# Own weights as plain float32 in two column halves, and own chunks moved towards keys and values

## The edit

On "few" cores (`HALVES`) own weights aren't split any more. TensorE multiplies the plain float32 chunk with a plain operand of 64 rows: contraction tile 0 writes rows 0 to 63 of the bank, tile 1 rows 64 to 127, one matmul of 512 columns each; `keep` and `join` add the two as before. The blocks of u take one matmul of 79 rows for a tile. Own operands are no longer kept in two parts, so `turn_lo`, `split_pooled`, the second half of `finish_attention` and the intermediate `hg` fall away. Only KV chunks are cast and subtracted, in rings of 2. The raw ring has 11 places, and 4 more in the space of `w_hi` and `w_lo` when the last KV chunk is used; a load waits for `used` of the chunk that held its place. Input and splits are prepared 5 places ahead instead of 3.

The order: g_attn comes ahead of u. Two own chunks stand behind every KV chunk (64). The 36 that are left up to the pooling map are spread over 44 places (8 places have no chunk). Attention starts 2 places behind the last KV chunk and a unit every 2 places. Sample rows stand first in every operand; xs is now a part of xq. g_pool is kept in 128 rows and goes through the sigmoid in two parts. Core 0 keeps its splits, its ring and its products, and gets the new order, with a unit every 2.5 places.

```diff
-BLOCK_TILES = ([KD] * 2 + [KD] * 2 + [KD] * 8 + [KC] * 4 + [AW // P] * 4 + [KD] * 4
+BLOCK_TILES = ([KD] * 2 + [KD] * 4 + [KD] * 2 + [KD] * 4 + [KC] * 4 + [AW // P] * 4 + [KD] * 4
                + [KD] * (2 * FF // COL) + [FT] * 4)
-B_Q, B_U, B_GATE, B_GATE_POOL, B_POOL, B_ATTN, B_OUT, B_FF = 0, 2, 4, 8, 12, 16, 20, 24
+B_Q, B_GATE, B_U, B_GATE_POOL, B_POOL, B_ATTN, B_OUT, B_FF = 0, 2, 6, 8, 12, 16, 20, 24
...
+BESIDE = [2] * (4 * KV_CHUNKS)
+PAUSED = 44
 STREAM = [c for n, chunk in enumerate(KV_STREAM) for c in [chunk] + OWN_STREAM[sum(BESIDE[:n]):sum(BESIDE[:n + 1])]]
-STREAM += OWN_STREAM[sum(BESIDE):]
-CHUNKS = len(STREAM)
+SPREAD = OWN_STREAM[sum(BESIDE):OWN_STREAM.index((OWN_B, B_ATTN, 0))]
+for place in range(PAUSED):
+    due = SPREAD[place * len(SPREAD) // PAUSED:(place + 1) * len(SPREAD) // PAUSED]
+    STREAM += due or [(REST, 0, 0)]
+STREAM += OWN_STREAM[OWN_STREAM.index((OWN_B, B_ATTN, 0)):]
+PLACES = len(STREAM)
+CHUNK_AT = [n for n in range(PLACES) if STREAM[n][0] != REST]
...
-RAW, PARTS, AHEAD = 5, 4, 3
+CONST_AT = 3
...
-AT_FIRST = KV_LAST[-1] + 5
-SPLIT_POOLED = FIRST[B_POOL] - 4
+AT_FIRST = KV_LAST[-1] + 2
+SPLIT_POOLED = FIRST[B_POOL] - 2
...
+    def split(s, n):
+        return STREAM[n][0] == KV or (STREAM[n][0] == OWN_B and not s.HALVES)
+
+    def ring(s):
+
+
+        s.SPLIT_AT = [n for n in range(PLACES) if s.split(n)]
+        s.SPLIT = {n: i for i, n in enumerate(s.SPLIT_AT)}
+        extra = 2 * s.PARTS if s.HALVES else 0
+        s.SLOTS = s.RAW + extra
+        holds = {slot: -1 for slot in range(s.RAW)} | {slot: KV_LAST[-1] for slot in range(s.RAW, s.SLOTS)}
+        s.SLOT, s.HELD_BY, s.TIMES, times = {}, {}, {}, [0] * s.SLOTS
+        for n in CHUNK_AT:
+            slot = min(holds, key=lambda k: (holds[k], k))
+            s.SLOT[n], s.HELD_BY[n] = slot, holds[slot]
+            times[slot] += 1
+            s.TIMES[n] = times[slot]
+            holds[slot] = n
...
-ROLES = [Role("few", MANY, FEW, TOKENS, True, 2.3), Role("many", 0, MANY, P, False, 3)]
+ROLES = [Role("few", MANY, FEW, TOKENS, True, 2, 11, 2, 5), Role("many", 0, MANY, P, False, 2.5, 5, 4, 3)]
...
-                    if n >= RAW:
-                        sp.wait_ge(lo_made, n - RAW + 1)
-                        if STREAM[n - RAW][0] == KV:
-
-                            sp.wait_ge(used, n - RAW + 1)
-                    sp.dma_start(mem.raw[n % RAW][:, :, :].rearrange("p k c -> p (k c)"),
-                                 a["weights"][n]).then_inc(loaded[n % RAW], 16)
-
+                    before = s.HELD_BY[n]
+                    if before >= 0 and s.HALVES:
+                        sp.wait_ge(used, DONE[before])
+                    elif before >= 0:
+                        sp.wait_ge(lo_made, s.SPLIT[before] + 1)
+                        if STREAM[before][0] == KV:
+
+                            sp.wait_ge(used, DONE[before])
+                    sp.dma_start(raw(n)[:, :, :].rearrange("p k c -> p (k c)"),
+                                 a["weights"][DONE[n] - 1]).then_inc(loaded[s.SLOT[n]], 16)
...
                 def own_chunk(n):
                     _, i, j = STREAM[n]
-                    pe.wait_ge(lo_made, n + 1)
+                    pe.wait_ge(*(arrived(n) if s.HALVES else (lo_made, s.SPLIT[n] + 1)))
...
-                        if B_U <= i < B_GATE:
-                            mm = products(bank(i)[0:s.URO, :], mem.xo_hi[:, at, 0:s.URO], mem.xo_lo[:, at, 0:s.URO], n, k,
-                                          first, last)
-                        elif s.PAIRED:
-
-                            x = operand(i)[:, at, :]
-                            nc.tensor.matmul(bank(i)[0:part_rows, :], x, mem.w_hi[n % PARTS][:, k, :], start=first, stop=False)
-                            mm = nc.tensor.matmul(bank(i)[0:part_rows, :], x, mem.w_lo[n % PARTS][:, k, :], start=False,
-                                                  stop=last)
+                        if not s.HALVES:
+                            width = s.URO if B_U <= i < B_GATE_POOL else s.ROWS
+                            x_hi, x_lo = ((mem.xb_hi[:, at, 0:width], mem.xb_lo[:, at, 0:width]) if i < B_POOL else
+                                          (operand(i)[:, at, 0:s.ROWS], operand(i)[:, at, s.ROWS:2 * s.ROWS]))
+                            mm = products(bank(i)[0:width, :], x_hi, x_lo, n, k, first, last)
+                        elif B_U <= i < B_GATE_POOL:
+                            mm = nc.tensor.matmul(bank(i)[0:s.URO, :], mem.xq[:, at, :], raw(n)[:, k, :], start=first, stop=last)
                         else:
-                            x_hi, x_lo = ((mem.xo_hi[:, at, 0:s.ROWS], mem.xo_lo[:, at, 0:s.ROWS]) if i < B_POOL else
-                                          (operand(i)[:, at, 0:s.ROWS], operand(i)[:, at, s.ROWS:2 * s.ROWS]))
-                            mm = products(bank(i)[0:s.ROWS, :], x_hi, x_lo, n, k, first, last)
+
+                            mm = nc.tensor.matmul(bank(i)[k * s.ROWS:(k + 1) * s.ROWS, :], operand(i)[:, at, 0:s.ROWS],
+                                                  raw(n)[:, k, :], start=j == 0, stop=kt >= BLOCK_TILES[i] - KC)
...
+                        for h in range(G_PARTS):
+                            gate(mem.gp, mem.gp_in, h)
+                    if 0 < n - s.AT_END <= G_PARTS:
+                        gate(mem.ga, mem.ga_in, n - s.AT_END - 1)
...
+                    if s.HALVES:
+                        nc.vector.tensor_tensor(mem.h_x[:, 4 * m:4 * m + 4, :], src, g, ALU.mult).then_inc(t_made, 1)
+                    else:
+                        nc.vector.tensor_tensor(mem.hg[:, :, :], src, g, ALU.mult).then_inc(scaled, 1)
...
-                    nc.gpsimd.tensor_tensor(mem.xs[:, tiles, :], mem.xb_hi[:, tiles, s.SEQ:s.TOK].bitcast(F32),
-                                            mem.xb_lo[:, tiles, s.SEQ:s.TOK].bitcast(F32), ALU.add).then_inc(xs_made, 1)
-
-                    if s.PAIRED:
-                        for at, x in ((0, mem.xb_hi), (s.ROWS, mem.xb_lo)):
-                            for t0, t1, src in parts[:2]:
-                                op = nc.gpsimd.tensor_copy(mem.xq[:, tiles, at + t0:at + t1],
-                                                           x[:, tiles, src:src + t1 - t0].bitcast(F32))
-                    else:
-                        op = input_of_u(tiles)
-                    op.then_inc(own_made, 1)
+                    nc.gpsimd.tensor_tensor(mem.xq[:, tiles, :], mem.xb_hi[:, tiles, 0:width].bitcast(F32),
+                                            mem.xb_lo[:, tiles, 0:width].bitcast(F32), ALU.add).then_inc(own_made, 1)
...
                 def prepare(n):
                     for i in pieces(n):
                         input_rest(i)
-                    split_lo(n)
+                    if s.split(n):
+                        split_lo(n)
```

More of the change, by code:

```diff
@@ L124, with __init__ @@
 class Role:
-    def __init__(s, name, start, own, seq, paired, every):
-        s.name, s.START, s.OWN, s.SEQ, s.PAIRED = name, start, own, seq, paired
+    def __init__(s, name, start, own, seq, halves, every, raw, parts, ahead):
+        s.name, s.START, s.OWN, s.SEQ = name, start, own, seq
+        s.HALVES = halves
+        s.RAW, s.PARTS, s.AHEAD = raw, parts, ahead
         s.ROWS = s.OWN + NT
@@ L174, in u_rows @@
     def u_rows(s, u):
-        return s.QW if s.kind_of(u) == PROMPT and not s.PAIRED else P
+        return s.QW if s.kind_of(u) == PROMPT and not s.HALVES else P
     def at_step(s, n, lag):
@@ L214, in constants @@
     return c
+SAMPLE_FIRST = True
 def prompt_order(core):
@@ L277, in __init__ @@
-        self.hg, self.silu, self.hid = late[0], late[1:3], late[3:5]
-        if not s.PAIRED:
-            self.xq = None
-        nats, (self.u_nat, self.u_ext, self.win_a, self.win_b, self.wT), (self.pool_x,), self.sq = region(
-            [(f"nat{i}", [P, COL], F32) for i in range(s.NAT)] + [("hsq0", [P, COL], F32), ("hsq1", [P, COL], F32)],
+        gate = [P, D // 2] if s.HALVES else [s.ROWS, D]
+        (self.ga_in,), = region((("ga_in", gate, F32),))
+        if s.HALVES:
+            (self.gp_in,), = region((("gp_in", gate, F32),))
@@ L457, in products @@
                     for i, (x, w) in enumerate(((x_hi, mem.w_hi), (x_lo, mem.w_hi), (x_hi, mem.w_lo))):
[L458 removed]
+                        mm = nc.tensor.matmul(out, x, w[part(n)][:, k, :], start=start and i == 0, stop=stop and i == 2)
                     return mm
@@ L1309, in gpsimd @@
-                pool.wait_ge(total_zeroed, 2)
+                for at in range(0, XS, S_TILE):
+                    nc.gpsimd.tensor_copy(mem.total_s[:, at:at + NT], mem.total[:, 0:NT])
                 for row in range(0, part_rows, s.ROWS):
-                    for t0, t1, at in parts[:2]:
-                        op = nc.gpsimd.tensor_copy(twice[:, row + t0:row + t1], mem.total[:, at:at + t1 - t0])
+                    op = nc.gpsimd.tensor_copy(mem.total_o[:, row:row + s.ROWS], mem.total[:, 0:s.ROWS])
```

(2 more changed lines are left out.)

354 lines of the change are left out of this document (180 added, 174 removed).

## What the kernel has to compute

```
h = rms_norm(x) @ w_in                  # 2048 -> q, k, v (1024 each), u (1024), g_attn, g_pool (2048 each)
q, k = rms_norm per head (16 heads x 64)
a = stick_breaking(q, k, v)             # z = q.k / 8 + bias; log sigmoid(z) + sum of log sigmoid(-z) behind
p = (trailing mean of u, windows 2, 4, 8, 16) - u, one linear map for each of 4 groups, times pool_scale
mixed = sigmoid(g_attn) * (a @ w_attn_proj) + sigmoid(g_pool) * p
x = x + mixed @ w_out
x = x + (silu(gate) * up) @ w_down      # gate, up = rms_norm(x) @ w_gate_up, 5632 each
```

## Where the time went without the edit

| | |
|---|---|
| Median of 3 runs (lowest, highest) | 985.42 us (984.7, 991.61) |
| Profiled execution, span of the slowest core (7) | 979.2 us |
| Spans: core 0; cores 1 to 7 | 857.2; 953.5 to 979.2 us |
| Busy: PE, DVE, ACT, POOL | 769.4, 680.8, 602.4, 185.3 us |
| Bytes moved, mean | 257.36 MB, 263 GB/s |
| Cast L711, subtraction L1006, mean of 444 | 1.046, 1.267 us |
| Load of a 64-column operand, L630, mean | 0.137 us |

### Profiler output for the unedited kernel

How to read it: one execution, slowest core, us unless ns; L and a number is a source line. 1 busy time by engine, 2 the same in 40 slices (tenths; PEclk the granted TensorE clock), 3 DMA queues, 4 the chain that set the end, 5 groups by cost and what they waited for, 6 DMA issues and landing times.

```text
span 979.2 us, 9624 instructions; the slowest of 8 cores (857.2 to 979.2 us)
## 1 busy us (share of the span) xinstructions
PE 769.4 (79%) x3327; PEld 501.2 (51%) x3327; DVE 680.8 (70%) x671; ACT 602.4 (62%) x735; POOL 185.3 (19%) x178
## 2 busy tenths in 40 slices
PE   4999998999985777676677877777777777777775
PEld 3777776777753444354544544444444444444443
DVE  5948356444455787477788887787877777777775
ACT  5645354453456777484667876766766666666664
POOL 5970000006032476337311000000000000000000
PEclk9999999999987999777898999999989989999998
DMA  7844454455559899977799999999999999999995
GB/s 229 244 134 135 129 155 140 165 194 187 194 196 326 291 305 336 306 261 242 234 321 311 307 326 315 312 316 317 306 313 300 309 290 304 314 320 320 316 310 183
DMA packets 71064, 257.36 MB, mean 263 GB/s; under 512 B 8233, under 2 KB 8361, under 8 KB 70880
## 3 DMA queue, kind: packets, MB, share of 16 engines
q1 hardware_dynamic: 66000, 239.19, 75.9%
q0 software_dynamic: 5008, 17.49, 5.3%
HBM read 255.52 MB, written 1.17 MB: 262 GB/s over the span
## 4 chain that ended last, share of the span: by engine, by line
DMA 33%; PE 30%; DVE 16%; ACT 11%; issue 5%; POOL 3%; SPq 0%; ACTq 0%; DVEq 0%; POOLq 0%
DMA few_raw<-weights 31%; PE ps L458 21%; DVE few_w_lo L1006 12%; ACT few_w_hi L711 8%; PE ps L516 4%; PE ps L517 3%; PE ps L485 2%; DMA few_kc<-cache_k,few_index_k 2%; POOL few_ga L1418 1%; POOL few_mp L1421 1%; DMA few_x_raw<-xT 1%; DVE few_sum L1137 1%; DVE few_hid L1191 1%; ACT few_soft L856 1%; ACT few_soft L858 1%
## 5 line engine op out<-in xcount | busy, mean ns | idle before, releaser
L1006 DVE TENSOR_TENSOR few_w_lo<-few_raw,few_w_hi 128x1024 fp32r<-128x1024 f32 x444 | 558.3, 1267 | 258.7 <-ACT few_w_hi L711 254.4
L711 ACT CAST few_w_hi<-few_raw 128x1024 fp32r<-128x1024 f32 x444 | 462.0, 1046 | 305.3 <-DMA few_raw<-weights 236.7
L516 PE MATMUL ps<-few_w_hi,few_h_x 128*128 128x512 f32 x352 | 166.9, 474 | 69.1 <-DVE few_w_lo L1006 67.7
L517 PE MATMUL ps<-few_w_lo,few_h_x 128*128 128x512 f32 x352 | 151.0, 429 | 0.0
L516 PEld LDWEIGHTS ps<-few_w_hi,few_h_x 128*128 128x128 f32 x352 | 73.5, 209 | 139.1 <-DVE few_w_lo L1006 126.7
L458 PE MATMUL ps<-few_w_hi,few_xb_hi 128*128 128x512 f32 x256 | 103.1, 403 | 14.0 <-DVE few_w_lo L1006 14.0
L516 PE MATMUL ps<-few_w_hi,few_act_x 128*128 128x512 f32 x176 | 80.1, 455 | 38.9 <-DVE few_w_lo L1006 36.5
L458 PE MATMUL ps<-few_w_hi,few_xb_lo 128*128 128x512 f32 x256 | 102.2, 399 | 0.0
L458 PE MATMUL ps<-few_w_lo,few_xb_hi 128*128 128x512 f32 x256 | 102.0, 399 | 0.0
L516 PE MATMUL ps<-few_w_hi,few_xq 128*128 128x512 f32 x160 | 77.5, 484 | 9.9 <-DVE few_w_lo L1006 9.9
L517 PEld LDWEIGHTS ps<-few_w_lo,few_h_x 128*128 128x128 f32 x352 | 74.0, 210 | 11.4
(11 more groups left out here) (183 smaller groups left out, 752.6 us busy)
## 6 DMA issues: line engine op xcount, KB each, us to landing
few_raw<-weights SPq DMA_DIRECT2D x444, 512.0 KB, 5.7
few_x_raw<-xT SPq DMA_DIRECT2D x8, 516.0 KB, 8.5
few_psc<-pool_scale SPq DMA_DIRECT2D x1, 512.0 KB, 6.3
few_x_own<-x_own SPq DMA_DIRECT2D x1, 512.0 KB, 7.0
y<-few_y SPq DMA_DIRECT2D x4, 128.0 KB, 4.8
few_const<-const SPq DMA_DIRECT2D x1, 462.5 KB, 13.4
few_kc<-cache_k,few_index_k POOLq DMA_INDIRECT x16, 12.3
few_vc<-cache_v,few_index_v POOLq DMA_INDIRECT x16, 10.2
```

What stands on the lines that cost most here:

```text
L516: nc.tensor.matmul(bank(i)[0:part_rows, :], x, mem.w_hi[n % PARTS][:, k, :], start=first, stop=False)
L517: mm = nc.tensor.matmul(bank(i)[0:part_rows, :], x, mem.w_lo[n % PARTS][:, k, :], start=False, stop=last)
L711: nc.scalar.copy(mem.w_hi[n % PARTS][:, :, :], mem.raw[n % RAW][:, :, :]).then_inc(hi_made, 1)
L1006: nc.vector.tensor_tensor(mem.w_lo[n % PARTS][:, :, :], mem.raw[n % RAW][:, :, :], mem.w_hi[n % PARTS][:, :, :].bitcast(F32), ALU.subtract ...
```

## A guess before measuring

TensorE was taken to bound keys and values, DMA the feed-forward. End of attention 443 (307 + 32 + 104), 496 to the last chunk and 9 of tail give a 948 us span; with 6.2 over it, 954 us, range 920 to 990.

## Timing with the edit

The edit saved 5.3% of the run time.

The changed kernel took 934.48 us (median of 4 runs, 931.59 to 953.51) beside 985.06 us for the kernel before on the same chip (984.4 to 991.61): a ratio of 0.9467 [0.9403, 0.9531]. The profiled execution took 934.92 us with a span of 932.5 on its slowest core, 7. Core 0 has 887.0, so a core with few tokens still sets the end. A second measurement on another chip gave 0.9472 (run 6). In some executions the cores of one die show a lower granted clock and take some per cent longer (run 12: 0.77 to 0.88 and 969 us instead of 929): the ratios, the intervals and the two times each of runs 3 and 12 leave them out, the other medians don't.

A forecast was written before the change was run, and what follows sets the result against it.

The forecast's parts named there:

- rival A: Attention hides better: ten us a pair or less DMA idling, and 1.60 us a chunk: 930 us; chance 0.13.
- T: The instant at which the stage with keys and values ends on a core with few tokens: 307 us, before 282.
- Step 1: Own chunk on TensorE: plain float32 halves side by side take 0.97 us, no change; bounds 0.86 and 1.72.
- Rival C: Operand loads in the open on TensorE, 0.55 us more a chunk: 984 us, no measurable change; chance 0.12.
- Step 2: Keys and values: steps of 8.15 us, 9.7 with u, plus 15 for stalls and 4 for input: ends at 307.
- Step 3: Attention's start: window means, v_new and gathers become a new wait, 32 us to the first floor instead of 18.5.
- Step 4: Attention: 11.2 us a pair instead of 12.9, 104 us from first floor to the end; bounds 90 and 125.
- Step 5: End of attention to last chunk: DMA limits, 301 transfers of 1.647 us at 318 GB/s, 496 us.
- Step 6: The end after the last chunk: cast and subtraction go, 9 us instead of 11.8.
- B: Attention gains nothing, 125 us in place of 104, as ScalarE's and VectorE's latencies set its pace: 974 us; chance 0.20.
- D: Array halves don't run side by side, 1.72 to 1.85 us a chunk on TensorE: 1064 us; chance 0.06.
- E: TensorE's clock falls in the feed-forward, 1.75 us a chunk: 1008 us; chance 0.06.

The follow-up runs named there:

- run 6: The changed kernel measured again without any change, as the measure for other runs on that chip: 934.62 us, 0.9472 of the kernel before.
- run 12: Changed kernel with unread splits put back from the feed-forward on only, two buffers, ring of 9 and 13: 928.89 and 929.48 us, 0.948 of the kernel before.
- run 3: Changed kernel with unread splits put back for every own chunk, one buffer each, ring of 9 + 4: 1232.73 and 1233.91 us.
- run 2: Changed kernel with both contraction tiles of an own chunk in one half of the array, join dropped: 1035.45 us, 1.0533 of the kernel before.
- Run 5: Changed kernel with the blocks of u ahead of half of g_attn, measured on another chip: 915.97 us, 0.935 of the kernel before.
- Run 8: Kernel before with a raw ring of 7 for 5, 3 split buffers for 4, prepared 2 places ahead for 3: 957.99 us, 0.9708.
- run 1: Changed kernel with a raw ring of 5, no 4 extra places, prepared 3 places ahead: 953.07 us, 0.9696 of the kernel before.
- run 7: Changed kernel with unread splits put back for every own chunk, two buffers in turn, ring of 9 + 4: 975.87 us, 0.9892 of the kernel before.

## Review

### Why the prediction was right, and where it was not

The direction and the range (920 to 990) held; the forecast was 954 and the time 934.5. That is outside the 940 to 966 of the main account and next to the 930 of rival A. Three terms were each 6 to 7 us too long. Span by terms:

| term | predicted | measured | difference |
|---|---|---|---|
| T, keys and values over | 307 | 301.2 | -6 |
| T to the first floor | 32 | 26.2 | -6 |
| first floor to the end of attention | 104 | 105.8 | +2 |
| from there to the last chunk | 496 | 489.3 | -7 |
| tail | 9 | 10.0 | +1 |
| time over span (median less profiled span) | 6.2 | 2.0 | -4 |

**Step 1, an own chunk: held.** 0.97 us predicted, 0.93 measured, and run 2 shows the other bound: 1.79. Rival C, the loads in the open, falls: in two chunks are eight load records of 0.135 us, 1.1 us, and four matmuls of 0.86, two at a time 1.72, and both fit into 1.87 us. So the trace doesn't bear out, for two column halves that use all rows, the rule of the Trainium skill, "TensorE: Matmul & The Clock Gate", Part 3, that a load overlaps only where the row group differs.

**Step 2, T: mis-sized by 6.** The steps were right: 9.67 us with u for 9.7, and 8.15 (the chain's steps at 42.72 and 50.87) for the 8.15 that I had with two others (the row gives 8.12, 0.7 us less over 24 steps). The fault is in what was put on top: 15 for slow first steps and stalls and 4 for the input pieces, of which 301.2 - 15.5 - 274 = 12 came. TensorE started 1.5 us later than before, at 15.50, a cost that I hadn't seen: input pieces now land 14.7 us after their issue instead of 8.5, with more chunks in the queue.

**Step 3, the new wait: right in kind, 6 too long.** The window means took 10.3 us and not 15.5. In the kernel before they lay beside VectorE's splits; now VectorE was idle. Run 5 shows the difference within one kernel: the 128 x 120 operation takes 0.42 us, and 1.41 at 251.13, where VectorE has begun a subtraction at 251.03 that lasts to 252.25. I took the old duration for work whose neighbour the change removes.

**Step 4, attention: the sum held, by two misses that cancel.** The floors came 9.7 us apart ((395.40 - 327.40) / 7), not 11.2, which is the pace of rival A. The transfers that I counted for a pair were too many both times: 8.6 x 1.6 = 13.8 us for pairs that took 12.9, and 7.3 x 1.6 = 11.7 for pairs that took 9.7. What the pace won was lost behind the last floor: 38 us to the end, and TensorE waited 23.8 us in the stage for key and value pages, where it had waited 15.2 before and I had counted 8 as saved. The DMA share was 0.92, not below 0.9. From T to the end of attention it took 132 us, where rival A, which had the DMA idle less and 1.60 us a chunk, gave 930. With 489.3 / 301 = 1.63 us a chunk behind it, the time lies nearer to A than to my forecast; that the sum of 104 came out is luck.

**Step 5, the stream: the rate mis-sized, and one reason wrong.** I had 318 GB/s; it was 319 over the gates and 328 after; the count of 301 transfers held (158 MB were moved from 432 to 918 us). I took the 0.97 of the earlier trace rows for nearly all that DMA can give, with ScalarE's waits as proof. Run 8 shows that it was the ring: at 1.68 us a chunk (512 KB at 312 GB/s), 1.4 of 5 places were with ScalarE and VectorE on the mean ((1.05 + 1.27) / 1.68), and the 5.7 / 1.68 = 3.4 transfers under way left the 16 engines idle at times. Both more places (run 8: 328) and shorter holding (run 1: 330) cure it. An engine that waits for DMA shows that DMA is late, not that it is full. What I said of the splits in the feed-forward, that they are late only because their chunk was, holds there once the ring is deep (runs 7 and 12). What step 2 says of the 412 splits, "all of them beside other work", does not: at keys and values, in attention and at the gates they cost 41 us of span when put back into the new order (run 7).

**Step 6, the end:** 10.0 us for 9.

**Rivals.** B, attention gains nothing: no, from the first floor to its end it took 105.8 us in place of 127. D: the price was right in kind (run 2), the condition didn't hold. E, a lower clock in the feed-forward: the granted clock there was 0.99 to 1.00, higher than before (0.94), with TensorE busy two thirds of the time. The 0.82 of the attention window comes from its start and its end: the clock was 0.50, the lower of its two levels, from 315 to 335 us, where TensorE stood 24.6 us for the first unit, and 0.74 from 400 to 433; from 340 to 360 it was 1.00.

**Open.** How the 14 us by which T is later in run 7 divide is only partly seen: the unread splits are 17 us of the chain; TensorE waited 19.8 us for key/value splits instead of 16.5, 7.5 instead of 1.0 for the transposes of keys, and its clock was 0.98 for 1.00. At attention's start the window means take 10.8 us for 10.3, but begin 2 us later behind T, with two unread casts of ScalarE (317.31 and 320.11 us) ahead of them. At the gates GpSimd's operations are 38 us of the chain from 458 to 560, where they are 15 us of it from 433 to 560 in the changed kernel; that their length is what delays run 7 there fits its waits, but no run isolates it from the later VectorE and ScalarE. The ring of 9 + 4 without splits was not tried, nor was a ring deeper than 7 under the kernel before, nor the plain matmuls alone in the old order; for the first, run 12 bounds the cost near nothing.

### What to carry to other kernels

Where DMA is the last limit, count the megabytes that each stage has moved by fixed times: a change pays where that sum grows, and it names the stage even if all the work moved. A DMA share of 0.97 with engines waiting for it isn't yet the ceiling: compare the issue-to-landing time with places times the transfer time, and try two more places before anything larger. Serial GpSimd work belongs under the stage that TensorE bounds: behind it, 10.3 us of window means cost 12 to 18 here. And before work is called hidden because its engines have time, look at what stands behind it in their program order (run 7).
